# An mLSTM prefix reordered by token block, and five modulation column groups multiplied later

## The diff under test

In the prefix the projections of q and k are made for block 0 alone, and v for block 0 alone; q of block 1 follows the output projection of block 0, k of block 1 follows the scores of the first two heads, v and the second output gate of block 1 go into slots 1, 2 and 6 of the first window. The weights of q, k and v are loaded into the arena, where they stay until block 1 has used them, and the third to the eighth gather wait for that. Three groups of `w_ada` go through VectorE, by the ring; two go through GpSimd; the other five go straight through TensorE (`ada_direct`: eight matmuls with `silu(c)` broadcast as the weights) in slots 13, 15, 17, 19 and 21 of the last choice, that of layer 1, block 1, in the third window. The choice units of the first window and its plan of slots by group are shifted. Not shown: ScalarE's side, which evacuates the banks in the new order, and the two gate projections, which now alternate.

```diff
--- before.py
+++ after.py
@@ -58,8 +58,9 @@
 NEG = -1e30
 
 ADA_COLS = (0, 1, 2, 3, 6, 7, 8, 9, 4, 5)
-ADA_FAR = ADA_COLS[4:7]
-ADA_POOL = ADA_COLS[7:]
+ADA_DVE = ADA_COLS[:3]
+ADA_POOL = ADA_COLS[8:]
+ADA_DIRECT = ADA_COLS[3:8]
 ADA_GATES = (10, 11)
 SLOT = 4096
 NW = 4
@@ -88,14 +89,18 @@
 
 M_GROUPS = ((0, 2), (1, 3), (4, 6), (5, 7))
 M_START = (0, 4, 8, 12)
+SECOND_V = (1, 2)
+SECOND_OG = 6
+FIRST_PQ = (8, 12)
 M_END = M_START[-1] + 5
 M_OUT = M_END + 4
 M_NORM = M_OUT + 2
 SECOND_PQ = M_NORM + 4
 JOINT = SECOND_PQ + 3
-UNIT_START = (None, 0, 6, 15, JOINT + 1) + tuple(JOINT + 7 + USTEPS * u for u in range(EARLY[1]))
+UNIT_START = (None, 0, 12, 18, JOINT + 1) + tuple(JOINT + 7 + USTEPS * u for u in range(EARLY[1]))
 FIRST_SLOTS = UNIT_START[-1] + USTEPS + 5
 RMS_SLOTS = ("rms", "rms sqrt", "rms apply")
+DIRECT_AT = (13, 15, 17, 19, 21)
 PQ_AT = len(SUM_SLOTS) + len(PLE_SLOTS) + len(MLA_SLOTS) + ATT_SLOTS + len(OUT_SLOTS) + 2
 NEXT_SLOTS = tuple(PQ_AT + PQ_SLOTS[2 + tb] for tb in range(TB))
 
...
@@ -276,12 +281,13 @@
             self.wait()
 
 
-    c = carve(arena)
-    A = dict(og0=c(H, 128), h0=c(H, 128), hT0=c(KC, P))
-
-    far = [c(KC, 512) for _ in range(3)]
+    area = [arena[:, i * SLOT:(i + 1) * SLOT].rearrange("p (k n) -> p k n", k=KC) for i in range(4)]
+    c = carve(work)
+    A = dict(h0=c(H, 128), og0=c(H, 128))
     c = carve(work[:, 2304:4096])
     A.update(tm0=c(2, 4, P), qT0=c(4, P))
+    A["hT0"] = A["tm0"].rearrange("p a b t -> p (a b t)").rearrange("p (k t) -> p k t", k=KC)
+    first_keys = A["qT0"].rearrange("p a t -> p (a t)")
     c = carve(keepr[:, 1536:])
     A.update(kT=c(4, T), qT1=c(4, P), v=c(TB, H, 129))
     c = carve(work)
...
+            w, rec = take(rows(a["w_ada_2"][0], j * 512, 512), KC, 512)
+            pe.wait_ge(sem("silu_c"), 1)
+            o = open_(f"ada{j}")
+            for k in range(KC):
+                ins = mm(o[:, :], scT[:, k:k + 1].broadcast_to([P, P]), w[:, k, :], k == 0, k == KC - 1)
+            close(ins, f"ada{j}")
+            last_use(rec, f"ada{j}")
 
         def ada_late(i, j):
             w = late_ada[i]
...
@@ -528,26 +541,43 @@
 
         pe.wait_ge(sem("xT_loaded"), 16)
         win = a["a_w_in"][0]
-        w, rec = take(rows(win, A_G, 2 * H), KC, 2 * H)
-        ahead = {nm: load_slot(rows(win, c0, 512), KC, 512) for nm, c0 in (("q", 0), ("k", H * QK))}
-        ada_far(0, ADA_COLS[0])
-        ahead["v0"] = load_slot(rows(win, A_V, 512), KC, 512)
-        featT("gi", w, xT, slice(0, H), KC, m=H)
-        featT("gf", w, xT, slice(H, 2 * H), KC, m=H)
-        last_use(rec, "gf")
-        ahead["v1"] = load_slot(rows(win, A_V + 512, 512), KC, 512)
-        for i in (1, 2):
-            ada_far(i, ADA_COLS[i])
+        gate_rec = load_slot(rows(win, A_G, 2 * H), KC, 2 * H, s=0)
+        aux(area[0], rows(win, 0, 512), "q_weights")
+        aux(area[1], rows(win, H * QK, 512), "k_weights")
+        ada_rec = {ADA_DVE[0]: ada_ring(ADA_DVE[0], 2)}
+        aux(area[2], rows(win, A_V, 512), "v0_weights")
+        aux(area[3], rows(win, A_V + 512, 512), "v1_weights")
+        ada_rec[ADA_DVE[1]] = ada_ring(ADA_DVE[1], 3)
+        og_rec = [load_slot(rows(win, A_O + x * 512, 512), KC, 512, s=x) for x in range(2)]
+        out_w = {x: load_slot(rows(a["a_w_out"][0], x * 512, 512), KC, 512, s=2 + x) for x in range(2)}
+        aux(lnp[:, :, :], a["lnp"][0, 0], "lnp")
+
+        w, _ = taken(gate_rec)
+        gi, gf = open_("gi"), open_("gf")
+        for k in range(KC):
+            at_i = mm(gi[0:H, 0:T], w[:, k, 0:H], xT[:, k, :], k == 0, k == KC - 1)
+            at_f = mm(gf[32:32 + H, 0:T], w[:, k, H:2 * H], xT[:, k, :], k == 0, k == KC - 1)
+        close(at_i, "gi")
+        close(at_f, "gf")
+        last_use(gate_rec, "gf")
+
+        def queries_or_keys(nm, x, tb, chunks):
+            name = f"{nm}_{tb}"
+            if chunks[0] == 0:
+                pe.wait_ge(sem(f"{nm}_weights"), 16)
+                open_(name)
+            for ch in chunks:
+                ins = feat(bank(name), ch * P, area[x], xT, slice(ch * P, (ch + 1) * P), range(KC), KC, cols(tb))
+            if chunks[-1] == 3:
+                close(ins, name)
+
+        def values(tb, half):
+            pe.wait_ge(sem(f"v{half}_weights"), 16)
+            tok(f"v_{tb}_{half}", xT, area[2 + half], cols(tb), 512, KC)
+
+        queries_or_keys("q", 0, 0, range(4))
+        queries_or_keys("k", 1, 0, range(4))
         pe.wait_ge(sem("consts"), 1)
-        for x, nm in enumerate("qk"):
-            w, rec = taken(ahead[nm])
-            for ch in range(4):
-                featT(f"{nm}{ch}", w, xT, slice(ch * P, (ch + 1) * P), KC)
-                if nm == "k" and ch == 1:
-                    ada_sum(ADA_COLS[0])
-                    ada_far(0, ADA_COLS[3], ADA_COLS[0])
-            last_use(rec, f"{nm}3")
-            ahead[f"og{x}"] = load_slot(rows(win, A_O + x * 512, 512), KC, 512)
         pe.wait_ge(sem("gates"), 1)
         o = open_("acol")
         for tb in range(TB):
...
@@ -607,15 +631,9 @@
                 ins = mm(bank(f"mS0_{p}")[:, e * P:(e + 1) * P], A["kT"][m_rows(p), e, 0:P], A["q"][0][m_rows(p), e, :])
                 if e == 3:
                     close(ins, f"mS0_{p}")
-        for half in range(2):
-            w, rec = taken(ahead[f"v{half}"])
-            for tb in range(TB):
-                tok(f"v_{tb}_{half}", xT, w, cols(tb), 512, KC)
-                if tb != half:
-                    ada_sum(ADA_COLS[1 + half])
-                    ada_far(1 + half, ADA_FAR[half], ADA_COLS[1 + half])
-            last_use(rec, f"v_1_{half}")
...
+        values(0, 1)
+        ada_sum(ADA_DVE[0])
+        last_use(ada_rec[ADA_DVE[0]], f"ada{ADA_DVE[0]}")
         for half in range(2):
             moved(pe, f"v_0_{half}")
         pe.wait_ge(sem("v_ones"), 1)
@@ -623,29 +641,37 @@
             moved(pe, f"mS0_{p}")
         for g in range(4):
             m_out(0, g, lambda h, s: A["tm0"][:, h % 2, h // 2, :])
-        ow = [taken(ahead[f"og{half}"]) for half in range(2)]
-
-        def gated(tb, half, ks=range(KC)):
+
+        def gated(tb, half):
             nm = f"og_{tb}_{half}"
-            tok(nm, xT, ow[half][0], cols(tb), 512, KC, ks=ks)
+            w, rec = taken(og_rec[half])
+            tok(nm, xT, w, cols(tb), 512, KC)
             if tb == 1:
 
                 held.add(place[nm][0])
-                if ks[-1] == KC - 1:
-                    last_use(ow[half][1], nm)
+                last_use(rec, nm)
 
         gated(0, 0)
         gated(0, 1)
-        ada_sum(ADA_COLS[3])
-        ada_far(0, ADA_FAR[2], ADA_COLS[3])
-        gated(1, 0, range(0, 4))
+        ada_rec[ADA_DVE[2]] = ada_ring(ADA_DVE[2], 0)
+        gated(1, 0)
+        pe.wait_ge(sem("small"), 16 * 3)
+        o = open_("gcol")
+        close(mm(o[:, 0:KC], ln_rows[96:96 + KC, :], ident[96:96 + KC, 96:96 + KC]), "gcol")
         turn_heads(0)
-        gated(1, 0, range(4, 8))
+        ada_sum(ADA_DVE[1])
+        last_use(ada_rec[ADA_DVE[1]], f"ada{ADA_DVE[1]}")
         out0(0, 0)
         out0(0, 1)
-        aux(lnp[:, :, :], a["lnp"][0, 0], "lnp")
-        ada_sum(ADA_FAR[0])
-        gated(1, 1)
+        queries_or_keys("q", 0, 1, range(4))
+        b, k = place["q_1"]
+        wq = rows(a["peer_w_q"][0], 0, 512)
+        for h in range(UH):
+            aux(area[0][:, :, h * 256:(h + 1) * 256], wq[:, :, h * 256:(h + 1) * 256], f"head{h}_weights",
+                (bank_full[b], k + 1) if h == 0 else None)
+        b, k = place["mS0_1"]
+        aux(first_keys, a["keysT"][0][:, 0:512], "first_keys", (bank_full[b], k + 1))
+        keys = load_slot(a["keysT"][0].unsqueeze(1), 1, 2048, s=0)
 
 
         key_w = {}
...
-        ada_sum(ADA_FAR[1])
         await_T("xT1", 0)
-        w, rec = take(rows(a["peer_w_q"][0], 0, 512), KC, 512)
-        keys = load_slot(a["keysT"][0].unsqueeze(1), 1, 2048)
         for h in range(UH):
+            pe.wait_ge(sem(f"head{h}_weights"), 16)
             o = open_(f"pq_head{h}")
             for e in range(2):
-                ins = feat(o, e * P, w, xT, slice((2 * h + e) * P, (2 * h + e + 1) * P), range(KC), KC, cols(0))
+                ch = 2 * h + e
+                ins = feat(o, e * P, area[0], xT, slice(ch * P, (ch + 1) * P), range(KC), KC, cols(0))
             close(ins, f"pq_head{h}")
-            if h == 0:
-                ada_sum(ADA_FAR[2])
             moved(pe, f"pq_head{h}")
             if h == 0:
-                key_w["k"] = taken(keys)
+                pe.wait_ge(sem("first_keys"), 16)
             o = open_(f"sc_head{h}")
             for e in range(2):
                 ch = 2 * h + e
-                ins = mm(o[:, e * P:(e + 1) * P], pq[:, ch, :], key_w["k"][0][:, 0, ch * P:(ch + 1) * P])
+                ins = mm(o[:, e * P:(e + 1) * P], pq[:, ch, :], first_keys[:, ch * P:(ch + 1) * P])
             close(ins, f"sc_head{h}")
-        last_use(rec, "pq_head1")
-        for half in range(2):
```

(126 more changed lines are left out.)

5 lines of the change are left out of this document (1 added, 4 removed).

## The computation

```python
def mlstm_mixer(x, w_in, b_if, hn_g, w_out):
    proj = x @ w_in                      # q 512, k 512, v 1024, input/forget gates 8 + 8, output gate 1024
    ...                                  # stabilised causal mLSTM, 8 heads, then a norm per head -> hn
    out = sigmoid(og) * hn
    return out @ w_out

def peer_ffn(x, w_q, sub_keys, u, v):    # 8 heads, product keys, top 16 experts of each head
    q = (xt @ w_q).reshape(T, 8, 2, 128)
    s = einsum('thcd,hcnd->thcn', q, sub_keys)
    ...                                  # per token and head: 16 experts; their rows of u and v are gathered
...
x = layer_norm(ALPHA * x + mlstm_mixer(x, ...))        # layer 0
x = layer_norm(ALPHA * x + peer_ffn(x, ...))
...                                                    # layer 1: MLA attention, a second peer_ffn
# second model block
mod = silu(c) @ w_ada + b_ada                          # w_ada: 1024 x 6144, 12 column groups of 512
sh1, sc1, g1, sh2, sc2, g2 = split(mod, 6)
h = modulate(rmsnorm(x), sh1, sc1)
```

## Where the time went without the edit

| | |
|---|---|
| time, median of 3 | 2109.69 us (2107.52 to 2111.28) |
| span of the profiled execution | 2110.4 us |
| TensorE busy | 1663.0 us (79%) |
| VectorE busy | 1212.2 us (57%) |
| ScalarE busy | 936.8 us (44%) |
| GpSimd busy | 662.2 us (31%) |
| DMA | 795.19 MB, mean 377 GB/s |
| chain of work that ended last | PE 46%, DMA 30%, DVE 13%, ACT 5% |

### One profiled run, no edit

How to read it: one execution, slowest core, us unless ns; L and a number is a source line. 1 busy time by engine, 2 the same in 40 slices (tenths; PEclk the granted TensorE clock), 3 DMA queues, 4 the chain that set the end, 5 groups by cost and what they waited for, 6 DMA issues and landing times.

```text
span 2110.4 us, 27278 instructions
## 1 busy us (share of the span) xinstructions
PE 1663.0 (79%) x10706; PEld 1381.1 (65%) x10706; DVE 1212.2 (57%) x3076; ACT 936.8 (44%) x1352; POOL 662.2 (31%) x629
## 2 busy tenths in 40 slices
PE   7977678756679777568987765767996978999998
PEld 5446558656558577556867654557884977688694
DVE  2888866767885556974556688654444334152212
ACT  2115644546455634554564445555653343243000
POOL 4933424334433323343333334543222321000000
PEclk9997878857899987669998757989997989999999
DMA  9949999999999999999999999999999999875975
GB/s 361 360 159 410 398 365 397 416 415 416 419 393 414 413 409 412 412 405 416 412 414 413 405 410 406 408 403 408 405 413 397 421 412 401 276 280 216 341 242 199
DMA packets 190447, 795.19 MB, mean 377 GB/s; under 512 B 14152, under 2 KB 32192, under 8 KB 121712
## 3 DMA queue, kind: packets, MB, share of 16 engines
q0 software_dynamic: 76144, 544.55, 63.1%
q1 hardware_dynamic: 113600, 248.26, 31.8%
q10 hardware_dynamic: 576, 0.66, 0.1%
HBM read 792.37 MB, written 1.05 MB: 376 GB/s over the span
## 4 chain that ended last, share of the span: by engine, by line
PE 46%; DMA 30%; DVE 13%; ACT 5%; issue 2%; POOL 2%; SPq 1%; DVEq 0%; ACTq 0%; POOLq 0%
PE bank L409 34%; DMA arena<-in_uv,eidx 19%; PE bank L719 11%; DVE arena L2315 5%; DMA ring<-in_peer_w_q 4%; DMA ring<-in_w_in_2r 4%; ACT arena L1581 3%; POOL arena L1566 2%; DMA ring<-in_w_out 2%; ACT L1581 1%; DVE arena L2100 1%; SPq L1444 1%; DVE y_tok L2242 1%; DVE y_tok L2238 1%; ACT mid_region L1581 1%
## 5 line engine op out<-in xcount | busy, mean ns | idle before, releaser
L1566 POOL DMA_INDIRECT arena<-in_uv,eidx x512 | 563.0, 1100 | 1073.5 <-PE bank L719 946.5
L719 PE MATMUL bank<-ident,arena 128*128 128x128 f32 x4096 | 648.4, 323 | 309.2 <-ACT arena L1581 309.1
L2315 DVE CUSTOM_DVE_ANT_0 arena<-arena,x_tok 128x1024 f32<-128x1024 f32 x512 | 620.1, 1224 | 404.4 <-DMA arena<-in_uv,eidx 400.8
L719 PEld LDWEIGHTS bank<-ident,arena 128*128 128x128 f32 x4096 | 575.0, 169 | 380.5 <-ACT arena L1581 367.4
L1581 ACT ACTIVATE arena<-arena,coef 128x1024 f32<-128x1024 f32 x512 | 559.5, 1141 | 96.2 <-DVE coef L2326 95.9
L409 PE MATMUL bank<-xT,ring 128*128 128x128 f32 (+3 forms) x3872 | 463.2, 287 | 44.5 <-DMA ring<-in_peer_w_q 23.7
L409 PEld LDWEIGHTS bank<-xT,ring 128*128 128x128 f32 (+2 forms) x3872 | 445.0, 192 | 61.5 <-DMA ring<-in_peer_w_q 24.4
L1581 ACT ACTIVATE glu<-dots 128x2 f32<-128x2 f32 x256 | 51.9, 203 | 552.9 <-DVE dots L2315 551.2
L409 PE MATMUL bank<-ring,xT 128*128 128x512 f32 (+3 forms) x384 | 160.9, 573 | 15.9 <-DMA ring<-in_w_in_2r 13.0
L1581 ACT ACT_TABLE_LOAD x123 | 157.8, 1283 | 3.0 <-PEq L2921 0.8
L409 PE MATMUL bank<-ring,mid_region 128*128 128x512 f32 (+2 forms) x424 | 125.4, 459 | 17.0 <-DMA ring<-in_w_out 15.8
(11 more groups left out here) (293 smaller groups left out, 1166.1 us busy)
## 6 DMA issues: line engine op xcount, KB each, us to landing
ring<-in_w_in_2r SPq DMA_DIRECT2D x16, 2048.0 KB, 22.8
ring<-in_peer_w_q SPq DMA_DIRECT2D x14, 2048.0 KB, 31.7
ring<-in_w_ffn_down SPq DMA_DIRECT2D x10, 2048.0 KB, 8.6
arena<-in_w_ada SPq DMA_DIRECT2D x9, 2048.0 KB, 15.2
ring<-in_ple_w_gate SPq DMA_DIRECT2D x8, 2048.0 KB, 22.8
ring<-in_a_w_in SPq DMA_DIRECT2D x6, 2048.0 KB, 21.7
ring<-in_w_ffn_gate SPq DMA_DIRECT2D x8, 1408.0 KB, 11.3
ring<-in_w_ffn_up SPq DMA_DIRECT2D x8, 1408.0 KB, 11.2
```

Of the source, the lines that this page charges most:

```text
L719: ins = nc.tensor.matmul(bank(f"pe{l}_{tb}_{c // 4}")[:, (c % 4) * P:(c % 4 + 1) * P], gath[:, s, D + c * P:D + (c + 1) * P], ident[:, :], ...
L1566: pool.indirect_dma_start(gath[:, i % SLOTS, :], None, a["uv"], bass.IndirectOffsetOnAxis(ap=eidx[:, tb, i:i + 1], axis=0)).then_inc(sem(f ...
L2315: v.tensor_tensor_reduce(out=gath[:, s, 0:D], in0=gath[:, s, 0:D], in1=xt[:, tb, :], scale=1.0, scalar=0.0, op0=ALU.mult, op1=ALU.add, acc ...
```

## Timing with the edit

Change in run time: +1.9%.

The changed kernel takes 2151.62 us (median of 4, 2148.52 to 2154.6) against 2110.02 us in the same job: ratio 1.0191, 95% interval 1.0175 to 1.0208. It is slower by 41 us. The forecast was 2098 us, in a range of 2084 to 2111 us.

A forecast was written before the change was run, and what follows sets the result against it. Bounds: the first block's mLSTM chain until the first gather, then full DMA. First gather 38 us earlier, minus 25 us for third-window bytes, is 13 us, less 1 us for stalls: 2098 us, range 2084 to 2111 us.

The forecast's parts named there:

- The charge for the first window: First window, beside gathers: the second block's work moved there was charged no more than a few us.
- The lead: First gather: about 38 us earlier, near 118 us; only 25 us of third-window bytes and 1 us for stalls were deducted.
- The sum for the prefix: Ahead of the first gather: 14.6 + 6 + 23 - 6, so the first gather comes about 38 us earlier.
- three projections taken off TensorE: Ahead of the first choice: three 128x512 projections of the second block go, 24 matmuls of 607 ns, 14.6 us.
- three column groups weighted by VectorE: Between the first block's gated output and its residual: three groups of eight operations go, some 23 us off the chain.
- The 6 us given back for the wait between the residual halves: Prefix: five operations between residual halves, and second output weights waiting for a column sum, cost 6 us.
- The price of the third window: Beside the last choice: 10.5 MB at 414 GB/s costs 25 us; 24 us of TensorE matmuls should hide under transfers.
- The net gain: Whole kernel: 38 us gained at the first gather minus 25 us in the third window, 13 us, less 1 us stalls.
- The way to the other side: First window loses 20 us with VectorE already busy, third pays 25 us: about 2117 us; slower by over 0.2% 0.14.

## Afterwards

### Why the prediction was wrong

The main cause of the slowdown of 41 us (2151.6 against 2110.0 us): the change brings the first gather 28 us forward, but a first window in which TensorE stands still for weights (28 us less with the waits repaired) takes this lead and some 10 us more, and the modulation groups moved into the third window, where DMA was already full, cost 29 us.

- **The charge for the first window, "no more than a few us", is the step that failed.** The prediction put the second block's work into the first window and charged it so; it named crowded engines as the risk, and did not look at when the weight loads behind the moved work could start. TensorE waited 25.3 us for two loads of query weights. The first wait, 9.8 us: the second output-gate projection of block 1, moved behind the first choice, holds the only ring slot that these weights can use, so they are issued at 160.3 us instead of 148.5 us, among gathers instead of ahead of them, and take 13.2 instead of 8.0 us. The second, 15.5 us: the next load goes into the same slot when the first has been read, takes 25.5 us, and its projection comes four slots later instead of eight (a slot is a numbered place for other work between the groups of gathers). In the kernel before that load took 28.8 us, and nothing waited. What stands behind the waits in TensorE's program stands still, and with it the gathers: the ninth of the 512 gathers still starts 23.5 us earlier than in the kernel before, the 25th 8 us later. With the two projections reading weights already there (one load left out, the output-gate projection still in the window), the changed kernel took 2126.4 us. With the output-gate projection put back ahead of the choice it took 2140.3 us, and with the first query projection in slot 4 instead of 8 as well, nothing left out, 2123.9 us: 28 us of the 41. That the waits cost most of the lead is shown; up to 7 us of the 28 may be the output-gate projection itself, which leaves the window with the first wait.
- **The lead was worth less than forecast even without the waits.** In that repaired kernel the first gather comes 29.6 us before that of the kernel before, and the 128th 15.6 us. So 14 us go to the moved work, where a few were charged, 10.7 us of them between the first gather and the ninth.
- **The sum for the prefix, 38 us, was too large; it measured 28.** The prediction added the time of three projections taken off TensorE (14.6 us), half of the keys' (6 us) and that of three column groups weighted by VectorE (23 us), and took off 6 us. The projections and the weighting were added, though in the kernel before the two ran beside each other. With the modulation part alone put into the kernel before (VectorE's weighting gone from the prefix, the projections left), the first gather came 10.5 us earlier, not 23, because TensorE then ran without a gap. In the other direction, one projection was mis-sized: it is 8 matmuls in the program but 16 records of 128x512 in the trace, 6.9 us (three in a row took 20.8 us) and not 8 times 607 ns. The three removed were 21 us, not 14.6. By the same count the five direct products were 80 records and some 35 us of TensorE, not 24.
- **The 6 us given back for the wait between the residual halves were too many: it cost the first gather 2 us.** VectorE waited 7.75 us there for the last group's load, until 96.5 us, and wrote the second residual at 100.2 us, though the second output projection had ended at 94.8 us, 5.4 us earlier. But with these operations put behind the layer norm, and a column read that held TensorE up for 1.1 us put earlier, the first gather came only 1.9 us earlier, because TensorE then waited 5.1 us for the first query weights, whose load is issued when the queries of block 1 have been projected.
- **The price of the third window was right to 4 us, and so was its main reason.** 25 us were forecast from 10.5 MB at 414 GB/s, with TensorE's work hidden. Leaving the five groups out altogether saved 29 us, leaving out the loads alone saved 24 us (20 us in the stretch from gather 321 to 512). TensorE's work for them hid but for 5 to 7 us.
- **The net gain, 13 us, had no room for error.** With the waits repaired, and VectorE's last group moved behind the layer norm too, the 128th gather, the last of the first window, is 17 us ahead of the kernel before, and the time is some 10 us behind it: the third window alone outweighs the prefix. By sum, which no run tested, the pieces give the loss: 28 us of waits and 29 us of modulation groups, less 15.6 us of lead, are 41 us. The modulation part by itself made the kernel before slower too, 2126.6 us against 2111.9 us. With the waits repaired and two of the groups back in the prefix the best version took 2115.1 us, ratio 1.002 with an interval of 1.0011 to 1.0029.
- **The way to the other side that the prediction named** was the first window losing 20 us to crowded engines, ending at 2117 us. The window did lose, more than that (the difference at the gathers swings by 37.5 us from the first to the 128th), but more than half of it to waits and not to crowded engines: VectorE was less busy from 160 to 240 us than before (40.4 us against 68.2). The rest, 14 us in the repaired kernel, is nearer to what the prediction named.

What stays open: of the 37.5 us, the waits (with the projection that moved with the first) explain 20 to 25, by where the 128th gather starts in the two runs without them (512.7 and 507.2 us instead of 532.4). Between the first gather and the ninth 4.4 us go in the changed kernel, while the gathers are held back and TensorE projects the values of block 1 for 14 us; how the rest divides between that held arena and the projections wasn't separated.

### What to carry to other kernels

When work moves, follow the buffers it holds and not only the engine time: ask for each load behind it which slot it goes into, whose last use frees that slot, how long after that its data are needed, and whether the load now starts inside a full DMA stretch. Time terms of two engines may only be added if the rows show one waiting for the other; where both are busy side by side, taking one away uncovers the other. And bytes moved into a stretch where DMA is full cost their time there (20 to 24 us of the 25 us that their number gave), so a lead bought by moving them has to be larger than that when it arrives, and not only where it begins.

### What was not expected of the hardware

The same 2 MB load took 13.2 us from issue to landing at 160.3 us and 25.5 us at 188.4 us, though the DMA share read lower around the second (0.65 from 180 to 200 us, 0.69 from 200 to 240 us) than around the first (0.87). Cut at the loads' own times, the stretches say otherwise:

```profile
160.00:174.00 14.00, 4.21 (x35) 3.84 (x34) 4.45 (x9) 8.00 (x10) 4.81 (x4) 0.71 0.99 386
174.00:188.00 14.00, 14.00 (x99) 13.64 (x98) 6.11 (x18) 2.39 (x3) 2.18 (x2) 0.80 0.33 119
188.00:200.00 12.00, 8.55 (x60) 7.89 (x58) 6.67 (x23) 9.98 (x12) 5.30 (x6) 0.86 1.00 398
200.00:214.00 14.00, 0.06 (x1) 0.06 (x1) 6.47 (x28) 3.55 (x5) 0.92 (x1) 0.63 0.96 392
214.00:230.00 16.00, 15.15 (x116) 14.55 (x116) 9.19 (x29) 2.74 (x5) 2.75 (x3) 0.90 0.26 85
```

While either load was under way DMA was full (0.96 to 1.00), and between them nearly idle (0.33, then 0.26), because the gathers, held up with TensorE, had not yet begun again. The second load shared the queues with a bunch of gathers, eight of them issued between 185.1 and 200.0 us; four were issued while the first was under way. So a share well under 1 over 20 or 40 us can be the mean of a full and an idle stretch, and doesn't say that a load issued in it lands fast.
